# Third chunk's sum, attention inverses, query norms and output loads put at other places in a hybrid decoder layer

### What does this kernel compute?

```python
def hybrid_layer(x, ...):              # x (4, 4096, 2048)
    h = rms_norm(x, norm_g)
    a_val, a_glu, a_gate, q, k, v, b_gate = split(h @ w_in)     # seven parts of 1024
    u = a_val * sigmoid(a_glu)
    u = causal_depthwise_conv(u, conv_w, conv_b)                # width 31
    u = silu(layer_norm(u, conv_norm_g, conv_norm_b))
    y_a = (u @ conv_pw_w + conv_pw_b) * silu(a_gate)
    q, k = rms_norm(q per head), rms_norm(k per head)           # 16 heads of 64
    o = dilated_attention_mixture(q, k, v)   # (window, dilation) = (128,1), (512,4), (2048,16)
    y_b = o * silu(b_gate)
    return x + concat([y_a, y_b]) @ w_out
```

### What was edited?

- Keys and values: the matmul that sums chunk 2's squares, with its rsqrt, moves from the end of chunk 0's values to behind the second value group of chunk 1; the writing of chunk 2's `hT` and the load of the next x move one step later there.
- Before attention: query projections 1 to 4 and all five query norms stand between the pointwise products.
- Attention: the query norm stands behind the values; the inverses go by a table `INV` (units 18, 21, 27 and 31 from the pair's start instead of 15, 19, 23 and 27), so those of groups 2 and 3 fall into the next pair's units 3 and 7; `tot` has a third pair of buffers; `mxo` has one buffer and one store for each group.
- Pair 7: 30 matmuls of the output projection (15 of the 16 row blocks for two output tiles) stand at its units 10, 14, 18 and 22, and wait for the `mix` loads by groups.
- Output: the prefill behind attention takes four further tiles; the load of `wo[1]` waits for the first three `xr` loads, `wo[2]` and `wo[3]` for output tiles 8 and 24.

```diff
@@ pool_program @@
-            for g in range(4):
-                gate_inverse(e, hp, g)
-                if hp < 7 and g < 2:
-                    copy_keys(e, hp + 1, 2 * g)
-                    copy_keys(e, hp + 1, 2 * g + 1)
+            if hp:
+                gate_inverse(e, hp - 1, 2)
+                gate_inverse(e, hp - 1, 3)
+            if hp < 7:
+                for g in range(4):
+                    copy_keys(e, hp + 1, g)
+            gate_inverse(e, hp, 0)
+            gate_inverse(e, hp, 1)
...
-        e.wait_ge(*T.at("mbst0", 6))
+        for g in range(4):
+            e.wait_ge(*T.at(f"mbst{g}", 6))
+        for i in range(3):
+            e.wait_ge(*T.at(f"xr{i}", i))
         e.dma_start(out=wo[1][:], in_=wo_d[1]).then_inc(*T.dma("wo1", 0))
         for i in (2, 3):
+            e.wait_ge(*T.at("oproj", 16 * i - 24))
             e.dma_start(out=wo[i][:], in_=wo_d[i]).then_inc(*T.dma(f"wo{i}", 0))
@@ sp_v, after_v, act_v, dve_v @@
-            if m == 1 and 1 <= k < 6:
+            if m == (2 if k == 1 else 1) and 1 <= k < 6:
                 sp_x(e, k + 2)
...
-                if k == 0 and n == 7:
+                if k == 1 and n == 1:
                     pe_ss1(e, 2)
...
-        if k == 0:
-            act_rs(e, 2)
+            if k == 1 and m == 0:
+                act_rs(e, 2)
...
-                if 1 <= k < 7 and m < 2:
-                    dve_hT(e, k + 1, 2 * m)
-                    dve_hT(e, k + 1, 2 * m + 1)
+                p = m - 1 if k == 1 else m
+                if 1 <= k < 7 and 0 <= p < 2:
+                    dve_hT(e, k + 1, 2 * p)
+                    dve_hT(e, k + 1, 2 * p + 1)
@@ pe_conv (dve_conv alike: dve_q behind products 1, 3, 5, 7, 9) @@
-        for j in range(2):
-            pe_q(e, j, 0, 16)
-            pe_qn(e, j)
+        pe_q(e, 0, 0, 16)
...
-            if n in (0, 2, 4):
-                pe_q(e, 2 + n // 2, 0, 16)
+            if n in (2, 4, 6, 8):
+                pe_q(e, n // 2, 0, 16)
...
-            if n in (1, 3, 5):
-                pe_qn(e, 2 + n // 2)
+            if n in (0, 2, 4, 6, 8):
+                pe_qn(e, n // 2)
@@ sp_attn @@
+    def sp_mx(e, hp, g):
+        e.wait_ge(*T.at("mixb", (hp, g)))
+        e.dma_start(out=mix_s[8 + hp][:, 512 * g:512 * g + 512], in_=mxo[g][:]).then_inc(*T.dma(f"mbst{g}", hp))
...
+            if hp >= 1:
+                sp_mx(e, hp - 1, 2)
+                sp_mx(e, hp - 1, 3)
...
+            if hp == 7:
+                for g in range(4):
+                    e.wait_ge(*T.at(f"mbst{g}", 6))
+                e.dma_start(out=mix[:, 14, :], in_=mix_s[14]).then_inc(*T.dma("mixl3", 14))
...
+                if g >= 2 and hp < 7:
+                    sp_mx(e, hp, g - 2)
@@ attention @@
+    INV = {24 * hp + ((18, 21, 27, 31) if hp < 7 else (15, 19, 23, 26))[g]: (hp, g) for hp in range(8) for g in range(4)}
...
+    def pe_out2(e, k):
...
+        for t in range(2):
+            for c in range(4 * k, min(4 * k + 4, 15)):
+                e.matmul(bank(6 + t), lhsT=mix[:, c, 128 * t:128 * t + 128], rhs=wo[0][:, c, :], start=(c == 0), stop=False)
 
     def pe_attn(e):
         for it in range(NIT + 2):
             if it < NIT:
                 pe_scores(e, it)
-            if GAP[it - 1] and it and GAP[it - 1][1]:
-                pe_qn(e, GAP[it - 1][0])
             if GAP[it]:
                 j, k = GAP[it]
                 pe_q(e, j, 8 * k, 8 * k + 8)
+            if it - 24 * 7 in (10, 14, 18, 22):
+                pe_out2(e, (it - 24 * 7 - 10) // 4)
             if it >= 2:
                 pe_values(e, it - 2)
+            if it and GAP[it - 1] and GAP[it - 1][1]:
+                pe_qn(e, GAP[it - 1][0])
...
-            n = it - 4
-            if n >= 0 and n % 24 >= 8 and n % 4 == 3:
-                hp, g = n // 24, (n % 24 - 8) // 4
+            if it in INV:
+                hp, g = INV[it]
...
-            n = it - 6
-            if n >= 0 and n % 24 >= 8 and n % 4 == 3:
-                hp, g = n // 24, (n % 24 - 8) // 4
+            if it - 2 in INV:
+                hp, g = INV[it - 2]
@@ pe_out @@
-            if n < 4:
+            if n < 6:
...
-                    e.wait_ge(*T.at("mixl", 14))
-                    e.wait_ge(*T.at("wo0", 0))
-                    for k in range(4):
+                    for k in range(2, 6):
                         for c in range(15):
-                            e.matmul(bank(k), lhsT=mix[:, c, 128 * k:128 * k + 128], rhs=wo[0][:, c, :], start=(c == 0), stop=False)
+                            e.matmul(bank((k + 6) % 8), lhsT=mix[:, c, 128 * k:128 * k + 128], rhs=wo[0][:, c, :],
+                                     start=(c == 0), stop=False)
```

More of the change, by code:

```diff
@@ L180, in build_once @@
     lnr = [sb(f"lnr{i}", [128, 512], F32) for i in range(2)]
-    mxo = [sb("mxo0", [128, 4, 512], BF16)]
+    tot = [None, None, [sb(f"tot2_{h}", [128, 512], F32) for h in range(2)]]
     vp1[0] = sb("vp1_0", [128, 17, 192], BF16)
@@ L196, in build_once @@
     sg[1] = sb("sg1", [128, 4, 512], BF16)
-    tot = [[sb(f"tot{i}_{h}", [128, 512], F32) for h in range(2)] for i in range(2)]
-    mxo.append(sb("mxo1", [128, 4, 512], BF16))
+    tot[0:2] = [[sb(f"tot{i}_{h}", [128, 512], F32) for h in range(2)] for i in range(2)]
+    mxo = [sb(f"mxo{g}", [128, 512], BF16) for g in range(4)]
     vp1[1] = sb("vp1_1", [128, 17, 192], BF16)
@@ L274, in pool_program @@
                 e.dma_start(out=wo[0][:], in_=wo_d[0]).then_inc(*T.dma("wo0", 0))
-            for g in range(4):
-                gate_inverse(e, hp, g)
-                if hp < 7 and g < 2:
-                    copy_keys(e, hp + 1, 2 * g)
-                    copy_keys(e, hp + 1, 2 * g + 1)
+            if hp:
[6 more added lines that the diff above has]
+            gate_inverse(e, hp, 1)
+        gate_inverse(e, 7, 2)
+        gate_inverse(e, 7, 3)
         e.wait_ge(*T.at("mixb", (7, 3)))
-        e.wait_ge(*T.at("mbst0", 6))
+        for g in range(4):
+            e.wait_ge(*T.at(f"mbst{g}", 6))
+        for i in range(3):
+            e.wait_ge(*T.at(f"xr{i}", i))
         e.dma_start(out=wo[1][:], in_=wo_d[1]).then_inc(*T.dma("wo1", 0))
         for i in (2, 3):
+            e.wait_ge(*T.at("oproj", 16 * i - 24))
             e.dma_start(out=wo[i][:], in_=wo_d[i]).then_inc(*T.dma(f"wo{i}", 0))
@@ L814, in dve_conv @@
             e.tensor_tensor(out=y[:, c], in0=y[:, c], in1=rb, op=ALU.mult).then_inc(*T.up("yn", c))
-        dve_q(e, 0)
-        dve_q(e, 1)
         for n in range(32):
@@ L823, in dve_conv @@
                                    op1=ALU.mult).then_inc(*T.up("ya", n))
-            if n in (1, 3, 5):
-                dve_q(e, 2 + n // 2)
+            if n in (1, 3, 5, 7, 9):
+                dve_q(e, n // 2)
     def sp_gates(e):
@@ L887, in sp_attn @@
                 sp_v1(e, hp + 1)
+            if hp >= 1:
+                sp_mx(e, hp - 1, 2)
+                sp_mx(e, hp - 1, 3)
+                if hp < 7:
+                    e.dma_start(out=sg[(hp + 1) % 2][:], in_=sg_s[hp + 1].rearrange("p (g n) -> p g n", g=4)
+                                ).then_inc(*T.dma(f"sg{(hp + 1) % 2}", hp + 1))
+            if hp == 7:
+                for g in range(4):
+                    e.wait_ge(*T.at(f"mbst{g}", 6))
+                e.dma_start(out=mix[:, 14, :], in_=mix_s[14]).then_inc(*T.dma("mixl3", 14))
             for g in range(4):
                 n = 4 * hp + g + 4
[L890 to L896, removed]
                 if n < 32:
@@ L899, in sp_attn @@
                     sp_vc(e, n)
+                if g >= 2 and hp < 7:
+                    sp_mx(e, hp, g - 2)
             if hp == 6:
                 for c in range(8):
[L902 to L909, removed]
+                    e.dma_start(out=mix[:, c, :], in_=mix_s[c]).then_inc(*T.dma(f"mixl{c // 4}", c))
+                for g in range(4):
+                    e.wait_ge(*T.at(f"mbst{g}", 5))
+                for c in range(8, 14):
+                    e.dma_start(out=mix[:, c, :], in_=mix_s[c]).then_inc(*T.dma("mixl2", c))
     def pe_q(e, j, c0, c1):
@@ L1049, in build_once, with tot_of @@
     GAP = [gap(it) for it in range(NIT + 8)]
+    INV = {24 * hp + ((18, 21, 27, 31) if hp < 7 else (15, 19, 23, 26))[g]: (hp, g) for hp in range(8) for g in range(4)}
+    def tot_of(hp, g):
+        return tot[(4 * hp + g) % 3]
+    def pe_out2(e, k):
+        if k == 0:
+            e.wait_ge(*T.at("qb", 31))
+            e.wait_ge(*T.at("wo0", 0))
+        if k < 3:
+            e.wait_ge(*T.at(f"mixl{k}", (3, 7, 13)[k]))
+        else:
+            e.wait_ge(*T.at("mixl3", 14))
+        for t in range(2):
+            for c in range(4 * k, min(4 * k + 4, 15)):
+                e.matmul(bank(6 + t), lhsT=mix[:, c, 128 * t:128 * t + 128], rhs=wo[0][:, c, :], start=(c == 0), stop=False)
     def pe_attn(e):
@@ L1082, in act_attn @@
                 for h in range(2):
-                    e.wait_ge(*T.at("oev", (n, h)))
```

(33 more changed lines are left out.)

### What does the profiler show before the change?

One profiled execution on the slowest core, in us unless ns is written; L12 is line 12 of the kernel. 1 busy time (PEld: TensorE's weight loads), 2 busy tenths in 40 slices (PEclk: granted clock), 3 DMA queues, 4 the chain that ended last, 5 costly groups with the idle time before them and its releaser, 6 DMA issues.

```text
span 1680.2 us, 25377 instructions; the slowest of 8 cores (1671.1 to 1680.2 us)
## 1 busy us (share of the span) xinstructions
PE 1554.6 (93%) x9292; PEld 771.8 (46%) x9292; DVE 660.8 (39%) x895; ACT 645.3 (38%) x959; POOL 283.8 (17%) x180
## 2 busy tenths in 40 slices
PE   3998999999999999999999999988888887889999
PEld 0443444444445555555444434444444444434444
DVE  2413224413312343432810003478888887321111
ACT  2541543453231122223565121288888887200000
POOL 1021430342102235222000000022121211100000
PEclk9999999999999999999999999999999997799999
DMA  9783245235332523433467620365565457895444
GB/s 245 135 207 101 91 142 151 67 109 151 77 80 42 107 60 73 89 79 76 112 152 151 136 38 38 117 151 119 132 142 141 121 133 177 200 250 168 153 154 131
DMA packets 166343, 209.97 MB, mean 125 GB/s; under 512 B 111824, under 2 KB 128720, under 8 KB 160208
## 3 DMA queue, kind: packets, MB, share of 16 engines
q1 hardware_dynamic: 158304, 168.50, 34.7%
q0 software_dynamic: 7920, 39.85, 14.9%
HBM read 189.91 MB, written 58.26 MB: 148 GB/s over the span
## 4 chain that ended last, share of the span: by engine, by line
PE 79%; DVE 6%; DMA 4%; issue 4%; ACT 4%; SPq 2%; POOL 0%; ACTq 0%; DVEq 0%; POOLq 0%
PE PP L600 13%; PE PP L634 13%; PE PP L415 13%; PE PP L435 13%; PE PP L1164 11%; PE PP L922 4%; PE PP L684 3%; PE PP L1027 2%; DVE pt L1115 2%; DMA xr<-xres 2%; PE PP L992 1%; PE PP L614 1%; DVE mxo L1141 1%; DMA xp<-xT 1%; ACT pt L1073 1%
## 5 line engine op out<-in xcount | busy, mean ns | idle before, releaser
L415 PE MATMUL PP<-hT,wk 128*128 128x512 bf16 x1024 | 235.1, 384 | 6.8 <-DVE hT L398 6.8
L600 PE MATMUL PP<-hT,ring 128*128 128x416 bf16 x1280 | 229.1, 339 | 0.0
L1073 ACT ACTIVATE pt<-PP 128x1024 bf16<-128x1024 f32 x192 | 190.4, 1019 | 97.8 <-PE PP L992 97.3
L435 PE MATMUL PP<-wv,hT 128*128 128x512 bf16 x1024 | 224.8, 381 | 0.0
L634 PE MATMUL PP<-hT,ring 128*128 128x512 bf16 x1024 | 221.5, 379 | 0.0
L1164 PE MATMUL PP<-wo,mix 128*128 128x512 bf16 x960 | 210.1, 382 | 6.8 <-DVE ot L1174 6.8
L600 PEld LDWEIGHTS PP<-hT,ring 128*128 128x128 bf16 x1280 | 125.1, 98 | 100.9
L1115 DVE TENSOR_TENSOR pt<-pt,masks 128x1024 bf16<-128x1024 bf16 x192 | 147.9, 796 | 42.9 <-ACT pt L1073 41.9
L415 PEld LDWEIGHTS PP<-hT,wk 128*128 128x128 bf16 x1024 | 100.6, 99 | 132.6 <-issue 14.4
L435 PEld LDWEIGHTS PP<-wv,hT 128*128 128x128 bf16 x1024 | 100.6, 98 | 124.4 <-issue 5.7
L634 PEld LDWEIGHTS PP<-hT,ring 128*128 128x128 bf16 x1024 | 100.2, 98 | 120.8
(11 more groups left out here) (89 smaller groups left out, 1439.6 us busy)
## 6 DMA issues: line engine op xcount, KB each, us to landing
xp<-xT SPq DMA_DIRECT2D x28, 1024.0 KB, 13.1
ring<-wsm POOLq DMA_DIRECT2D x40, 512.0 KB, 8.6
xr<-xres SPq DMA_DIRECT2D x64, 256.0 KB, 3.2
out<-ot SPq DMA_DIRECT2D x64, 256.0 KB, 2.2
v_s<-vst SPq DMA_DIRECT2D x32, 384.0 KB, 4.0
vcl<-v_s SPq DMA_DIRECT2D x32, 384.0 KB, 6.0
kT_s<-kTo SPq DMA_DIRECT2D x16, 512.0 KB, 3.1
kT<-kT_s SPq DMA_DIRECT2D x8, 1024.0 KB, 9.4
```

Source lines behind the costliest of these rows:

```text
L415: m = e.matmul(bank(KB[hp % 4]), lhsT=wk[hp][:, c, :], rhs=hT[:, c, (k % 4) * 512:(k % 4) * 512 + 512], start=(c == 0), stop=(c == 15))
L435: m = e.matmul(bank(6 + cb), lhsT=hT[:, c, t0:t0 + 128], rhs=wv[cb][:, c, :], start=(c == 0), stop=(c == 15))
L600: m = e.matmul(bank(b + n % 2)[:, 0:CH], lhsT=w[:, ck, :], rhs=hT[:, ck, CH * k:CH * k + CH], start=(ck == 0), stop=(ck == 15))
L1073: e.activation(out=pt[n % 3][:], in_=PP[n % 2][:], func=AF.Exp, scale=0.125).then_inc(*T.up("exp", n))
```

### What were the times without the change?

| | us |
|---|---|
| time, median of 3 runs | 1684.56 (1684.06 to 1685.74) |
| the profiled execution's own time | 1681.79 |
| its span, slowest core | 1680.2 (cores: 1671.1 to 1680.2) |
| TensorE busy | 1554.6 (93%) |
| VectorE / ScalarE busy | 660.8 (39%) / 645.3 (38%) |
| of 1250 to 1300: TensorE, VectorE, ScalarE busy | 40.26, 42.53, 40.80 of 50 |
| 1350 to 1400 and 1400 to 1450: granted clock of TensorE | 0.90 and 0.66 of full speed |
| `mix` loads, 15 of 512 KB, median from issue to landing | 22.5 |

### What was expected?

TensorE is busy 93% of the span, so only its idle time and slow stretches can be given back. 1684.6 - 5.5 - 7 - 11 - 14 = 1647 us, 8 in 10 between 1634 and 1662.

### What happened to the run time?

Faster: a run takes 2.8% less time than it did.

| | before | after |
|---|---|---|
| time, us | 1682.69 to 1685.74 | 1635.25, 1637.55 |
| ratio after / before | | 0.9716 (95% interval 0.9692 to 0.9739) |
| span of the slowest core, us | 1680.2 | 1633.7 |
| spans of the cores, us | 1671.1 to 1680.2 | 1619.1 to 1621.2 on four, 1631.8 to 1633.7 on four |

Two further runs after the change (1663.89 and 1715.65 us) had one die slower and at a lower granted clock, and are left out of the ratio. 0.9716 of 1684.3 is 1636.5, which is 48 us less.

What follows compares the result with a forecast made beforehand.

Steps and rivals of the forecast that it cites:

- Step 1: Chunk 2's sum: with its matmul two value groups later, TensorE's 5.68 us wait for the POOL partial sums goes, about -5.5 us.
- Step 2: Query projections ahead of the pointwise stage: each pointwise product fills a wait for qln or qsq, about -7 us.
- Step 3: Attention: waits for qsq behind inverses vanish, some of 23.2 us for masks go; 1.5 us a pair, about -11 us.
- The warning that a later norm: Attention: a later norm makes the next projection wait about 0.2 us more.
- Step 4: Output: 30 matmuls into pair 7, about -7; 4.37 and 6.8 us waits go; some 4 us stall; net about -14 us.
- The way to slower: Attention stalls 15 us at early output products, mix products lengthen pairs 1.5 us: about 1689 us; slower by over 0.2%: 0.04.

### Why was the prediction right, and where its steps missed?

Forecast were 1647 us with a range of 1634 to 1662; measured 1636.5 us (0.9716 of before). The direction and the range held, but the time is 10 us under the likeliest case, and two terms of the sum were wrong by more than that, in opposite directions: attention gave more than twice its 11 us, the output about 2 of its 14. That they cancelled in part is luck, and it kept the total near the forecast.

**Main cause of the outcome.** The largest part of the 48 us came from the new times of the softmax inverses, the ScalarE work (two Ln, one Exp) that turns the summed denominators of a query group into their inverse. A pair of heads has 24 units, each of scores, exp, mask product and values, and the inverses of its four groups moved from units 15, 19, 23 and 27 to 18, 21, 27 and 31. With the inverses alone put back the kernel took 0.9879 of before (1663 us), 27 us more than the changed kernel. From unit 8 of pair 0 to unit 14 of pair 6 ("pairs 0 to 6" here) attention took 282.8 us before, 259.5 after, and 281.2 with the inverses alone put back (medians of the cores). At the old times the three ScalarE instructions (1.9 us) stood ahead of a query square and the next exp at units 15 and 23, and the product that writes the mix stood on VectorE between the adds into `tot` and a mask at units 17, 21 and 25. TensorE waited 28.8 us for masks and 19.1 for squares in all of attention, after the change 15.7 and none.

**Step 1, the sum of chunk 2 (forecast -5.5 us): right mechanism, undersized.** The sum moved behind the second value group of the next chunk, and the wait of 5.68 us vanished. From the first key matmul to the keys of chunk 2, which leaves out how late a core started, it went from 133.6 to 125.9 us (medians), -7.7. The prediction counted only the wait. Behind it TensorE ran at the lower level of its clock (1.2 of 2.4 GHz): granted 0.50 in the 4 us that followed, the sum taking 2.05 us instead of 1.02.

**Step 2, query projections between the pointwise products (forecast -7): held.** The stretch from the first query projection to unit 8 of pair 0 went from 97.1 to 88.6 us, -8.5; ahead of attention six waits, 6.6 us together, became a single one of 0.39 us.

**Step 3, attention (forecast -11 at 1.5 us a pair): this is the step that failed in size.** The prediction named the right mechanism, inverses ahead of squares and masks, but took it for 1.5 us a pair, where it is over 3 in pairs 0 to 6. It cut the waits shown in the rows because the distance-1 units were to get a mix product more. Those units had room: in attention the waits for `qln` grew by 3.9 us in all, those for masks fell by 13.1. And it had no term for the groups acting together. With groups 0 and 1 alone at the new times the stretch fell by 2.1 us, with groups 2 and 3 alone by 6.0, with all four by 21.7 (each against all four at the old times). The warning that a later norm costs the next projection some time was right (waits for the query norm's logarithm, `qln`, 6.4 us with the norm early, 10.5 with it late), but the late norm paid 5.6 us on balance; with the inverses at their old times it paid only 1.9.

**Step 4, the output (forecast -14 net): this step failed too, in place and in size.** The prediction let 30 output products move into the last pair for -7 us, with a stall of some 4 us for the `mix` loads. Products and loads did collide, as foreseen, but at unit 10, the first place, for 9.4 us, and not at units 18 and 22 for 4; the loads were issued only as pair 7 began (the first eight took 15.1 us to issue). TensorE stood for the first group of them and then ran the products at half clock, at which it had been since before the stand (granted 0.50 from 1366 us, the stand began at 1369). From the last query projection to the first product with the last row block it took 82.1 us where it had taken 81.7, so the -7 did not come. With the same 30 products right behind the last values that stretch took 80.0 us and the kernel 0.9652 of before (1624 us), 11 us less than the changed kernel; about 9 of the 11 came behind it, where no core stood for the residual loads any more.

The wait behind `ot` (the output tile's residual add, which waits for the residual loads; 4.3 to 8.4 us on the cores before) was expected to go and stayed, at 6.8 to 7.8 us, on four of eight cores, and the slowest core is the metric. From the last query projection to the end the slowest core took 303.7 us before and 297.7 after: -6.0, of which some 3.7 belong to the inverses' share in the last pairs (62.7 to 59.0 us to the last values when the products stand behind attention). So the output part gave about 2 us where 14 were forecast. The four cores without the wait took 286.1 to 288.1 us, near what the forecast wanted.

**The way to slower** that the prediction named, attention stalled by the early products until loads have landed, did happen, at 9 us instead of 15, against gains that were larger. The mix product that each pair newly hands to the next (two VectorE instructions) did not lengthen it: with groups 2 and 3 alone moved the stretch still fell by 6.0 us.

### What carries over to other kernels?

When several engines work in program order and each is about 80% busy, look for the places where a long side task stands just ahead of a short one that another engine needs at once, and move it to the unit where nothing waits; check all such places together, since here one half of the move gave 2 us, the other 6, and both gave 22. Work that depends on a transfer is a risk in the middle of a pipelined stage: put right behind the stage it found its data there without a wait, and the time fell by 11 us, of which 2 came in that stretch and the rest behind it, in waits for other loads. A wait that is to be removed in the metric of the slowest core has to be checked on every core, not on one.

### What did the runs show of the hardware?

- After 5.7 us of standing, TensorE was granted 0.50 (1.2 of 2.4 GHz) for the next 4 us. Such a wait cost about 8 us rather than 5.7. In pair 7 of the changed kernel it was granted 0.50 from 1366 to 1382 us, which covers the stand from 1369 us on and the eight products behind it (3.57 us instead of 1.89). Here the clock had fallen ahead of the stand: from 1362 to 1366 us it was granted 0.68 while TensorE was busy 2.29 of 4 us, with no single wait over 1.3 us.

```profile
130.00:137.00 7.00, 1.32 (x7) 0.50 (x5) 0.69 (x1) 0.33 (x1) 5.71 (x3) 0.82 0.21 56
137.00:141.00 4.00, 4.00 (x8) 1.41 (x9) 0.00 (x0) 1.23 (x2) 0.00 (x0) 0.50 0.02 6
```

These are windows of the kernel before: us, busy time of TensorE, its weight loads, VectorE, ScalarE and GpSimd, then the granted clock, the share of the DMA engines and GB/s.

- Four mask products, whose median is 0.69 us, took 4.34 us in a row while GpSimd multiplied a gate and copied keys (one by one 0.69, 1.65, 1.12 and 1.12 us). VectorE and GpSimd of the kernel before:

```profile
1159.03 4.34 DVE L1115 TENSOR_TENSOR pt<-pt,masks 128x1024 bf16<-128x1024 bf16 x4
```

```profile
1159.48 1.25 POOL L1105 TENSOR_TENSOR lnr<-lnr,sg 128x512 f32<-128x512 f32 x1 [4.51 <-ACT lnr L1087]
1160.68 2.14 POOL L1097 COPY kp<-kT 128x544 bf16<-128x544 bf16 x2
```

After the change all masks together took 137.5 us instead of 147.9. The Trainium skill ("SBUF — State Buffer", in "SBUF: two separate sides") calls the port pair that these two engines share "an **exclusive lock**, not a bandwidth split", also for a VectorE instruction with two SBUF inputs beside a GpSimd one that reads SBUF. The slow masks beside GpSimd's work agree with a conflict of that kind. The key copies were no main cause here: with them at their new place but inverses and norm at the old ones, the masks took 144.0 us and pairs 0 to 6 283.1, as before (282.8). How much the gate products did, which moved with the inverses, was not separated.

- In the two runs of the changed kernel that the ratio rests on, one core of each pair 0/1, 2/3, 4/5 and 6/7 was 11 to 15 us slower than the other, and which one it was differed between the runs; with the products late all eight spans lie within 6.1 us of one another in the profiled run. The difference arises where the weight and residual loads meet, in the output part: in the profiled run the slower core of each pair had issued its `wo[1]` load 2.0 to 4.1 us later than the other, and the load took 18.0 to 18.5 us instead of 14.2 to 14.5. That the two cores of a pair share something in the path of the loads is a guess that no run here tested.
